# Six fp32 products of zeros at the head of TensorE's program, with the load of the small gate weight behind them

## The edit

TensorE's program gets six fp32 products ahead of its first item. Each multiplies the cleared `w2_raw` (128 x 128 of it as the weights) by `w2_raw` (128 x 256) into a bank of `kx_ps` that nothing reads before it is written anew. They wait for the clearing by GpSimd. The load of `w2` now waits for the clearing and for the last of the six (`w2_free` at 2), since it overwrites what they read; SyncE issues its loads in order, so those behind `w2` in its program wait as well.

```diff
+WARM = 6
 FIRST = SH * HALO
...
         elif item == "w2":
-            queue.wait_ge(sem("w2_zero"), 1)
+            queue.wait_ge(sem("w2_free"), 2)
             queue.dma_start(w2_raw[0:LOW3, :], t_in["w2"]).then_inc(sem("w2_load"), 16)
...
-            pool.memset(w2_raw[:], 0.0).then_inc(sem("w2_zero"), 1)
+            pool.memset(w2_raw[:], 0.0).then_inc(sem("w2_free"), 1)
...
             from_window, from_state = range(GH, KD), range(GH)
+
+            pe.wait_ge(sem("w2_free"), 1)
+            for n in range(WARM):
+                last = pe.matmul(kx_ps[:, 0, 0:QK], w2_raw[:, 0:P], w2_raw[:], start=True, stop=True)
+            last.then_inc(sem("w2_free"), 1)

             for item in ORDER["pe"]:
```

## What the kernel has to compute

```python
h = rms_norm(x, norm1_w[l])
z = h @ w_in[l]
g_q, g_k, g_v, g_r, g_low, s_q, s_k, s_v = jnp.split(z, offsets, axis=-1)
o_gla = gla_mixer(g_q, g_k, g_v, g_r, g_low, gla_gk_w2[l], gla_gk_b[l], gla_norm_w[l])
    # gk = log_sigmoid((gk_low @ gk_w2 + gk_b)) / GLA_GATE_NORM, then a scan over chunks of 64
o_swa = swa_sink_mixer(s_q, s_k, s_v, positions, swa_sinks[l])
x = x + jnp.concatenate([o_gla, o_swa], axis=-1) @ w_out[l]
x = x + conv_ffn(rms_norm(x, norm2_w[l]), w_up[l], conv_w[l], conv_b[l], w_down[l])
return rms_norm(x, final_norm_w)
```

## Baseline

| | us |
|---|---|
| median of 3 runs (451.8 to 485.78) | 452.45 |
| span of the profiled execution, slowest core (core 4) | 450.4 |
| spans of the 8 cores | 439.9 to 450.4 |
| busy: TensorE products / weight loads | 431.5 / 396.7 |
| busy: VectorE / ScalarE / GpSimd | 345.3 / 279.7 / 47.2 |
| share of the ending chain: TensorE / DMA / ScalarE / VectorE | 80% / 8% / 4% / 3% |

### One profiled run, no edit

The page is one execution under the profiler, slowest core; times in us unless marked ns, Lnnn a source line. Parts: engine busy times, 40 slices in busy tenths (PEclk is TensorE's granted clock), DMA queues, the critical chain, the costliest instruction groups (busy, mean ns, idle before and its releaser), DMA issues.

```text
span 450.4 us, 8217 instructions; the slowest of 8 cores (439.9 to 450.4 us)
## 1 busy us (share of the span) xinstructions
PE 431.5 (96%) x3148; PEld 396.7 (88%) x3148; DVE 345.3 (77%) x636; ACT 279.7 (62%) x505; POOL 47.2 (10%) x82
## 2 busy tenths in 40 slices
PE   4989999999999999999999999999999999999994
PEld 1789999899999879888589999999999999999993
DVE  4988877877969896976376779887878778778783
ACT  4778656668756966757545667555555556556543
POOL 0013132222211231200002100000000000000001
PEclk9999999999999996999689999999999999999998
DMA  8994234636322221212924655555555555555102
GB/s 195 313 317 156 90 141 141 188 99 229 141 95 89 100 95 46 96 52 91 335 90 131 225 153 187 189 187 183 178 179 184 183 183 183 183 185 187 48 0 93
DMA packets 19972, 69.15 MB, mean 154 GB/s; under 512 B 2219, under 2 KB 2526, under 8 KB 19934
## 3 DMA queue, kind: packets, MB, share of 16 engines
q1 hardware_dynamic: 16190, 55.26, 38.1%
q0 software_dynamic: 3600, 13.11, 8.2%
q10 hardware_dynamic: 144, 0.26, 0.2%
HBM read 67.57 MB, written 1.05 MB: 152 GB/s over the span
## 4 chain that ended last, share of the span: by engine, by line
PE 80%; DMA 8%; ACT 4%; DVE 3%; SPq 2%; issue 2%; POOL 0%; DVEq 0%; ACTq 0%
PE kx_ps L592 9%; PE kx_ps L594 9%; PE kx_ps L593 8%; PE own_ps L592 8%; PE own_ps L594 7%; PE own_ps L593 7%; DMA x_cols_raw<-in_x_cols 4%; PE r_ps L592 4%; PE r_ps L594 4%; PE r_ps L593 4%; PE a_ps L592 4%; PE a_ps L594 4%; PE a_ps L593 4%; DMA x_rows_raw<-in_x_rows 2%; PE own_ps L747 2%
## 5 line engine op out<-in xcount | busy, mean ns | idle before, releaser
L1292 DVE TENSOR_TENSOR w_split<-w_raw,w_split 128x1024 fp32r<-128x1024 f32 x92 | 111.8, 1217 | 13.8 <-ACT w_split L983 13.5
L983 ACT ACTIVATE w_split<-w_raw 128x1024 fp32r<-128x1024 f32 x92 | 95.9, 1046 | 2.6 <-DMA w_raw<-in_stream 2.5
L592 PE MATMUL own_ps<-h_hi,w_split 128*128 128x258 f32 (+1 forms) x320 | 91.8, 287 | 1.1 <-issue 1.1
L594 PE MATMUL own_ps<-h_hi,w_split 128*128 128x258 f32 (+1 forms) x320 | 91.2, 285 | 0.0
L593 PE MATMUL own_ps<-h_lo,w_split 128*128 128x258 f32 (+1 forms) x320 | 91.2, 285 | 0.0
L592 PEld LDWEIGHTS own_ps<-h_hi,w_split 128*128 128x128 f32 x320 | 60.4, 189 | 2.4 <-issue 1.7
L593 PEld LDWEIGHTS own_ps<-h_lo,w_split 128*128 128x128 f32 x320 | 60.4, 189 | 0.5
L594 PEld LDWEIGHTS own_ps<-h_hi,w_split 128*128 128x128 f32 x320 | 60.2, 188 | 0.0
L1237 ACT ACTIVATE conv_gate<-gate_scaled,params 128x256 f32<-128x256 f32 x22 | 13.2, 602 | 36.1 <-DVE gate_scaled L1698 36.1
L593 PE MATMUL kx_ps<-w_split,gated_hi 128*128 128x512 f32 x88 | 34.8, 395 | 0.0
L594 PE MATMUL kx_ps<-w_split,gated_lo 128*128 128x512 f32 x88 | 34.8, 395 | 0.0
(11 more groups left out here) (391 smaller groups left out, 1136.8 us busy)
## 6 DMA issues: line engine op xcount, KB each, us to landing
w_raw<-in_stream SPq DMA_DIRECT2D x92, 512.0 KB, 3.6
x_cols_raw<-in_x_cols POOLq DMA_DIRECT2D x12, 512.0 KB, 5.5
x_rows_raw<-in_x_rows POOLq DMA_DIRECT2D x12, 512.0 KB, 4.8
x_own<-in_x_own SPq DMA_DIRECT2D x4, 384.0 KB, 7.0
wkl_raw<-in_wkl SPq DMA_DIRECT2D x4, 272.0 KB, 15.8
x_rows_raw<-in_x_rows SPq DMA_DIRECT2D x2, 512.0 KB, 17.9
x_cols_raw<-in_x_cols SPq DMA_DIRECT2D x2, 256.0 KB, 12.8
x_cols_raw<-in_x_cols SPq DMA_DIRECT2D x1, 512.0 KB, 18.8
```

The lines of the kernel that those rows point to most:

```text
L592: pe.matmul(dst, lhs[0], rhs[0], start=first, stop=False, skip_group_check=check)
L594: return pe.matmul(dst, lhs[1], rhs[0], start=False, stop=last, skip_group_check=check)
L983: act.activation(w_parts[slot(n)][0], w_raws[slot(n)][:], ACT.Copy).then_inc(sem("w_hi"), 1)
L1292: dve.tensor_tensor(lo, w_raws[slot(n)][:], hi.bitcast(F32), ALU.subtract).then_inc(sem("w_lo"), 1)
```

## A guess before measuring

The prediction took TensorE to bound the whole kernel, but saturated transfers to bound the first 20 us, where the change acts. It summed 452.45 - 0.2 and expected 452.1 us, between 450.8 and 453.6.

## On the chip

New time over old: 0.9948, so faster.

With the change the kernel took 447.63 us (median of 21 runs), against 450.11 us for the kernel before, run in turn with it 21 times; the ratio is 0.9948, with a 95% interval of 0.9927 to 0.9969. A few slow runs (473 and 492 us with the change, where the cores of one die had a lower granted clock, and 486 us before) are left out of the ratio. The kernel is faster by 0.5%, about 2.3 us by the ratio. The 452.45 us that the prediction started from was the median of three runs; the longer series puts the kernel before at 450.11 us.

What follows compares the result with a forecast made beforehand.

Steps and rivals of the forecast that it cites:

- The head is bound by transfers, so faster products of squares bring 0 to 0.3 us: First 20 us: up to 1 to 2 us of TensorE's time saved, of which 0 to 0.3 us reaches the end.
- The eight products of the squares run at full rate from 8 us: In the head: these products speed up, but the last part of x comes only after 13 us.
- The products of zeros take 5 us and end near 6 us, and the positions end about where they did: From 1.04 us: twelve instructions take 2.5 to 6.6 us, mostly hidden by TensorE's idle time; positions start about 1 us later.
- The later issue of the loads does nothing, since the queues hold 8 us of transfers: In the head: small weight and loads behind it issue 1 to 1.5 us later; queues hold some 2.5 MB, arrivals keep order.
- The slower outcome that was named: Second projection's weights and all behind them are delayed by 1.5 us, giving 453.9 us; no chance was given.
- The sum is the head's 0.2 us: Whole kernel: the effect in the first 20 us, taken off the base as 452.45 - 0.2.
- 452.45 us as the base: Whole kernel: time before the change from which the forecast subtracted 0.2 us, with run-to-run difference of some tenths.
- That the change would not show at 2%: Whole kernel: the prediction expected no change that 2% would show.

## Looking back

### Why the prediction was wrong: the change moved TensorE's code, and with it a fetch in mid-kernel

The measured outcome is a gain of 0.5% (ratio 0.9948, 0.9927 to 0.9969), 447.63 us against 450.11 us. Its main cause is that the six products are 24 more instructions in TensorE's program. Near 206 us SyncE issues eight chunks of weights of 512 KB within some 6 us (the burst). In the kernel before, a 16 KB fetch of TensorE's code fell 1.3 to 4.0 us behind the burst's issue, among its packets; with 24 more instructions ahead of it it stands at -0.6 to +0.9 us, ahead of the burst's first packet on every core. With that the burst's first chunk comes earlier, fewer cores wait for it, and on none does TensorE's clock fall behind that wait.

That it is the instructions and not the products is shown: with 24 semaphore instructions in place of the products the kernel took 447.88 us (ratio 0.9922, 0.9895 to 0.9949), and with the same early work in 12 instructions it took 451.39 us (0.9995, 0.9961 to 1.0028). That the gain arises behind 180 us is shown by the 24 semaphore instructions put there: 449.09 us, ratio 0.9955 (0.9917 to 0.9994). That it arises at the burst is read from the traces: the chunk's lateness and the falls of the clock behind it went in all four kernels with 24 more instructions, and in none of the others. That the fetch is the link between the place of the code and the late chunk is inferred: it is what moved with both.

Point by point:

- **"The head is bound by transfers, so faster products of squares bring 0 to 0.3 us": held, at nothing.** The first projections wait for split weights, and from 23 to 150 us no step of VectorE stood more than 0.1 us ahead of its old place, mean of the cores.
- **"The eight products of the squares run at full rate from 8 us": missed on six of eight cores.** There the granted clock fell to 0.50 for 3.4 or 6.8 us, from 7.4 to 9.2 us on. On core 4 they did run at full rate, a product instruction every 0.33 us in place of 0.64. The row from which the full rate had been taken (eight in 2.45 us) is one of weight loads and not of products; the last eight product instructions of the squares in the kernel before do follow each other at 0.32 us, so the rate was right. The first projections, which wait for transfers, show no cost of the fall.
- **"The products of zeros take 5 us and end near 6 us, and the positions end about where they did": nearly.** They take 5.5 us and end at 6.6 us on core 4, and VectorE's first step on the positions starts at 7.46 in place of 6.84 us on that core. At the split of the first weights no consequence is seen (14.9 us in place of 15.1, mean of the cores).
- **"The later issue of the loads does nothing, since the queues hold 8 us of transfers": held.** With the load issued late and no products the kernel took 451.94 us, ratio 1.0007 (0.9971 to 1.0042). That interval alone leaves room for 1.5 us; the traces settle it. The slower outcome that was named, the weights of the second projection 1.5 us later, did not come: with the change their split began at 18.80 us against 19.14 us on core 4. When the small weight was issued before the change, at 5.13 us, some 2.2 MB stood in the queues, 7 to 8 us of transfers.
- **"The sum is the head's 0.2 us": this step failed.** The prediction summed the path of one core through the first 20 us and took the other 430 us as untouched, because no line of them was edited. But every instruction of TensorE behind the head had moved by 24 places in its code. The missing term is at 206 us and differs from core to core: nothing on an undisturbed core, 3.7 to 5.3 us on a core whose clock fell there, 2.3 us of the slowest core's time by the ratio.
- **"452.45 us as the base": off by 2.3 us.** It was the median of three runs, one of them 485.78 us, and so the slower of the two others; 21 runs gave 450.11 us. About half of the distance between the forecast of 452.1 us and the measured time is this. The sum as written gives 452.25 us; nothing in it accounts for the last 0.15 us. That the change would not show at 2% held.

The chain from the fetch to the time, with what is shown at each link. "With the shift" are the four kernels with 24 more instructions of TensorE (the change; its products alone; 24 semaphore instructions at the head; the same behind 180 us). "Without" are the other four (the kernel before; the late load alone; three wide products, 12 instructions; 12 semaphore instructions). One execution of each on eight cores was profiled, 32 cores on either side.

1. *The chunk lands late.* A load counts as landed when all of its 16 parts are. In the kernel before, 15 of the 16 parts of the burst's first chunk had landed 0.3 us after the median one, and the last alone came 1.45 us after it (mean of eight cores; 1.75 us with the late load alone). With 24 more instructions, by any of the four edits, the last came 0.25 to 0.40 us after. These are means of eight cores; single ones lie between 0.07 and 3.2 us without the shift, and between 0.1 and 1.1 us with it. By the Trainium skill, "DMA: Bandwidth & Descriptors", section "Why a DMA increments its semaphore by 16 and not by 1", a transfer is spread over up to 16 engines that finish independently, and only the full count says that the data is there; the records agree, with 16 landings for each of these loads. That the late part is on the engine that also carried the fetch is inferred: the records do not name the engine of a packet. The fetch is a single packet that took 0.9 to 1.6 us in the kernel before and up to 2.9 us in the others.
2. *ScalarE waits, and TensorE behind it.* ScalarE has to split the chunk before it copies the recurrent state that TensorE multiplies next, and it is ready for the chunk 4.6 us after the issue. The chunk came up to 6.9 us after it in the kernels without the shift, so that TensorE stood still for 0.4 to 2.1 us on 18 of 32 cores; with the shift this was so on 4 of 32.
3. *The clock falls.* In the kernels without the shift, 7 of 32 cores had a granted clock of 0.50, the 1.2 GHz level, for 6.8 or 10.2 us, beginning between 215 and 220 us; with it, none of 32. The fetch was not alone in this: on six of the seven the first packet of the burst had started only 2.3 to 2.6 us after the issue (the cores of the kernel before without this delay: 0.94 to 1.06 us). With the shift nine cores had a start of 1.9 to 2.5 us, and none of them a fall; so on most cores it took both delays. Not each gap was followed by a fall: a gap of 1.5 us stayed without one, and one of 1.0 us had one. Where no fall followed, a gap cost little more than itself (236.8 us to the end after the gap of 1.5 us, against 235.2 us without a gap).
4. *The slowest core sets the time.* From the issue of the burst to the end, an undisturbed core takes 235.2 us. The seven cores with a fall took 238.9 to 240.5 us. Of 63 executions of the kernel before, 45 had at least one core above 448 us, of 19 with the change none. So the 3.7 to 5.3 us of a few cores became 3.0 us of the mean slowest core (448.7 to 445.7 us; 2.3 us by the ratio of runs taken in turn), while the mean core gained 1.1 us.

The fetch in blocks is also what the Trainium skill states, in "Runtime: NRT & Kernel Launch", section "Instruction fetch mechanics": code is refilled in 16 KiB blocks of 256 instructions by a DMA queue of the sequencer's own, at a cost that is "mostly hidden". The 25 packets of 16 KB on their own queue agree with the first part. At the burst too TensorE's wait ended with ScalarE's copies of the state (1.30 us on core 2 of the kernel before) and not with its code; what came late is a transfer of data that ran at the same time.

Left open: why 12 instructions left the fetch inside the burst instead of moving it half way. What the late start of the burst comes from: on some cores its first packet starts 1.9 to 2.5 us after the issue instead of 0.95 us (on four cores before, on four after). The three cores of the changed kernel on which TensorE still stood still (0.5 to 1.2 us) are all among these four. And whether the later arrival at the burst in the profiled execution of the changed kernel (1.3 us, mean of the cores) is a cost of the change.

### What to carry to other kernels

An edit that adds or removes instructions of TensorE moves all code behind it, and that alone made half a per cent here, most likely by where a 16 KB fetch falls among the data transfers. Before a small gain is credited to what the instructions do, replace them with as many that do nothing. When a program's time is that of the slowest of eight cores, compare the cores' spans over many runs and look for what only some cores show, since the mean or one profile hides it. A wait on a transfer ends with the slowest of its 16 parts, so a load at the head of a burst wants slack ahead of its first use; no run here tried to give it that.

### What the runs showed of the hardware that was not expected

- One 16 KB packet of instructions inside a burst of weight loads went with a last part of 16 that landed 1.45 us behind the median one, mean of eight cores (0.93 to 1.75 us in the four kernels with the fetch there); with the fetch ahead of the burst it was 0.25 to 0.40 us.
- After TensorE had stood still for 1.0 to 2.1 us the granted clock fell to 0.50 on 7 of 13 cores, though matmuls followed back to back, and came back after 6.8 or 10.2 us. Gap and fall together cost 3.7 to 5.3 us on such a core, two to five times the gap.
- The early products did raise the rate: the positions took 0.91 us in place of 1.64, though the granted clock is recorded as 1.00 for both. Behind them, with TensorE busy for only part of the time (2.29 of the 3.40 us up to 7.40 us on core 1), the clock fell on six of eight cores. Core 1 of the changed kernel, windows:

```profile
7.40:14.20 6.80, 4.63 (x7) 2.35 (x8) 6.45 (x15) 5.62 (x10) 0.00 (x0) 0.50 0.99 298
14.30:20.00 5.70, 5.70 (x27) 4.50 (x25) 4.63 (x8) 4.76 (x9) 0.00 (x0) 1.00 1.00 307
```

The first projection waits for its weights there, and the third chunk of weights is split at 22.6 us before and after (mean of the cores), so neither the gain nor the fall is seen there.
